# GpSimd makes the low parts of three more weight units of the input projections

## The edit

Units up to 8 are split in both layers: one more in layer 0 (unit 8), two more in layer 1 (units 7 and 8). ScalarE makes their high parts as for the others. Their low parts are made by GpSimd, which does so between the sample taps of conformer tiles 2 and 3, and VectorE leaves them out. VectorE waits on `lo_split` ahead of the next low part that it makes itself.

```diff
-SPLIT_IN = [range(1, 8), range(1, 7)]
+SPLIT_IN = [range(1, 9), range(1, 9)]
+POOL_LOW = [range(8, 9), range(7, 9)]
...
                 for c in range(CT):
+                    if c == CT - 1:
+                        for i in POOL_LOW[l]:
+                            s = in_split(l, i)
+                            pool.wait_ge(hi_split, s + 1)
+                            pool.wait_ge(lo_split, s)
+                            pool.tensor_tensor(wlo[s % NSPLIT][:, :], raw[unit_of(s) % NRAW][:, :],
+                                               whi[s % NSPLIT][:, :].bitcast(F32), ALU.subtract).then_inc(lo_split, 1)
                     bank, use, _ = tiles[(("in", l), CONF_UNITS[c], 0)]
...
-                    if i + LEAD in SPLIT_IN[l]:
+                    if i + LEAD in SPLIT_IN[l] and i + LEAD not in POOL_LOW[l]:
                         split_lo(in_split(l, i + LEAD))
...
                     if i == 3:
+                        dve.wait_ge(lo_split, S_AFTER[l])
                         split_lo(S_AFTER[l])
```

## What the kernel has to compute

```python
for layer in range(DEPTH):                                  # DEPTH = 2
    mod = (jax.nn.silu(c) @ w_ada[layer] + b_ada[layer])[:, None, :]
    shift1, scale1, gate1, shift2, scale2, gate2 = jnp.split(mod, N_MOD, axis=-1)
    h = rms_norm(x, g_norm1[layer]) * (1 + scale1) + shift1
    proj = h @ w_in[layer]                                  # the input projection
    qkv_in, z, b_raw, a_raw, glu_u, glu_g = jnp.split(proj, [o1, o2, o3, o4, o5], axis=-1)
    o_a, buf_a, s_a = gdn_mixer(qkv_in, z, b_raw, a_raw, ...)   # causal conv of 4 taps, chunked delta rule
    o_b, buf_b = conformer_conv(glu_u, glu_g, ...)              # causal depthwise conv of 31 taps
    x = x + gate1 * (jnp.concatenate([o_a, o_b], axis=-1) @ w_out[layer])
    h = rms_norm(x, g_norm2[layer]) * (1 + scale2) + shift2
    f = swiglu(...) if layer % 2 == 0 else moe_swiglu(...)      # dense, then top-2-of-8 experts
    x = x + gate2 * f
```

## Baseline

| | |
|---|---|
| time, median of 3 runs | 1755.4 us (1755.38 to 1758.68) |
| the profiled execution's own time, its span | 1753.83 us, 1751.1 us |
| TensorE matmul busy | 1707.0 us (97%) |
| VectorE busy | 1370.3 us (78%) |
| ScalarE busy | 1036.3 us (59%) |
| GpSimd busy | 82.3 us (5%) |
| chain of work that ended last | TensorE 90%, VectorE 7% |
| input projection with its mixer: layer 0, layer 1 | near 40 to 250 us, near 500 to 720 us |

### Its profile

One profiled execution on the slowest core, in us unless ns is written; L12 is line 12 of the kernel. 1 busy time (PEld: TensorE's weight loads), 2 busy tenths in 40 slices (PEclk: granted clock), 3 DMA queues, 4 the chain that ended last, 5 costly groups with the idle time before them and its releaser, 6 DMA issues.

```text
span 1751.1 us, 25384 instructions
## 1 busy us (share of the span) xinstructions
PE 1707.0 (97%) x9412; PEld 1431.6 (82%) x9412; DVE 1370.3 (78%) x1628; ACT 1036.3 (59%) x991; POOL 82.3 (5%) x97
## 2 busy tenths in 40 slices
PE   6999999999999999799999999999999999999998
PEld 3878979999978698578888888888888888888886
DVE  2799465554359973788898898988988988988998
ACT  3445424443333643177777777777767777777776
POOL 0113100000011130100000000000000000000000
PEclk9999999999999999799999999999999999999999
DMA  9885047444377501389999999999999999999997
GB/s 384 332 307 191 26 176 310 160 158 164 145 287 287 215 25 46 114 307 342 362 350 356 357 365 345 363 364 342 368 356 353 365 355 345 380 342 364 355 364 283
DMA packets 73385, 499.49 MB, mean 285 GB/s; under 512 B 8096, under 2 KB 8224, under 8 KB 15296
## 3 DMA queue, kind: packets, MB, share of 16 engines
q1 hardware_dynamic: 69728, 481.17, 72.9%
q0 software_dynamic: 3552, 16.87, 2.5%
HBM read 485.96 MB, written 12.05 MB: 284 GB/s over the span
## 4 chain that ended last, share of the span: by engine, by line
PE 90%; DVE 7%; DMA 1%; issue 1%; ACT 0%; SPq 0%; DVEq 0%; ACTq 0%
PE ps L2285 17%; PE ps L2286 17%; PE ps L2287 17%; PE ps L1733 5%; PE ps L1735 5%; PE ps L1734 5%; PE ps L2087 4%; PE ps L1916 3%; DVE yc L1145 2%; PE ps L1744 2%; PE ps L2262 1%; PE ps L2229 1%; DMA raw<-units 1%; PE ps L1824 1%; PE ps L1839 1%; PE ps L1837 1%
## 5 line engine op out<-in xcount | busy, mean ns | idle before, releaser
L1075 DVE TENSOR_TENSOR wlo<-raw,whi 128x2048 fp32r<-128x2048 f32 x383 | 874.4, 2292 | 177.8 <-ACT whi L691 176.9
L691 ACT ACTIVATE whi<-raw 128x2048 fp32r<-128x2048 f32 x384 | 736.6, 1918 | 257.6 <-PE ps L2287 203.4
L2285 PE MATMUL ps<-whi,ht_hi 128*128 128x512 f32 x896 | 355.1, 396 | 1.6 <-DVE ht_lo L1624 1.6
L2286 PE MATMUL ps<-wlo,ht_hi 128*128 128x512 f32 x896 | 349.4, 390 | 0.0
L2287 PE MATMUL ps<-whi,ht_lo 128*128 128x512 f32 x896 | 349.4, 390 | 0.0
L2287 PEld LDWEIGHTS ps<-whi,ht_lo 128*128 128x128 f32 x896 | 168.2, 188 | 35.9
L2285 PEld LDWEIGHTS ps<-whi,ht_hi 128*128 128x128 f32 x896 | 168.3, 188 | 34.7 <-issue 1.9
L2286 PEld LDWEIGHTS ps<-wlo,ht_hi 128*128 128x128 f32 x896 | 168.5, 188 | 31.5
L2285 PE MATMUL ps<-whi,at_hi 128*128 128x512 f32 x448 | 175.1, 391 | 0.0
L2286 PE MATMUL ps<-wlo,at_hi 128*128 128x512 f32 x448 | 174.4, 389 | 0.0
L2287 PE MATMUL ps<-whi,at_lo 128*128 128x512 f32 x448 | 174.4, 389 | 0.0
(11 more groups left out here) (351 smaller groups left out, 1997.3 us busy)
## 6 DMA issues: line engine op xcount, KB each, us to landing
raw<-units SPq DMA_DIRECT2D x447, 1024.0 KB, 7.0
raw<-units SPq DMA_DIRECT2D x16, 512.0 KB, 5.9
sst<-gdn_in POOLq DMA_DIRECT2D x8, 512.0 KB, 6.6
gdns_out<-sst POOLq DMA_DIRECT2D x8, 512.0 KB, 4.3
qst_out<-qpad POOLq DMA_DIRECT2D x2, 1890.0 KB, 10.8
cst_out<-cpad POOLq DMA_DIRECT2D x2, 1116.0 KB, 13.1
x<-x_in SPq DMA_DIRECT2D x1, 1152.0 KB, 9.0
y_out<-hf SPq DMA_DIRECT2D x2, 576.0 KB, 2.9
```

Of the source, the lines that this page charges most:

```text
L691: act.activation(whi[s % NSPLIT][:, :], raw[u % NRAW][:, :], ACT.Copy).then_inc(hi_split, 1)
L1075: dve.tensor_tensor(wlo[s % NSPLIT][:, :], raw[unit_of(s) % NRAW][:, :], whi[s % NSPLIT][:, :].bitcast(F32), ALU.subtract).then_inc(lo_spl ...
L2285: mm(ps[:, bank, :], a_hi[:, a], whi[u % NSPLIT][:, w], start=(first and i == 0), stop=False)
L2286: mm(ps[:, bank, :], a_hi[:, a], wlo[u % NSPLIT][:, w], start=False, stop=False)
```

## On the chip

Run time went up by 0.72%.

The changed kernel takes 1769.74 us (median of 6 runs) against 1756.41 us in the same comparison: a ratio of 1.0072, with a 95% interval of 1.005 to 1.0093. It is slower by about 0.7%. The profiled execution took 1773.3 us with a span of 1771.5 us; that of before took 1753.83 us with a span of 1751.1 us, so the two traces lie 20.4 us apart, further than the medians (13.3 us).

A forecast was written before the change was run, and what follows sets the result against it. VectorE, slowed by GpSimd's subtractions, was taken to set the end in layer 1 through its second modulation. 7 us (layer 1) + 2 (layer 0), less about 1, gave 8 us: 1763.5 us, range 1757 to 1769.

The forecast's parts named there:

- The direction: Whole kernel: slower by over 0.2% given 0.82, within 0.2% 0.13, faster by over 0.2% 0.05.
- TensorE's gain from the split: Projections: a split unit takes 6.6 us instead of 7.8 us, 4 us in all; in layer 1 it only lengthens a wait.
- The hidden stall: Layer 1, unit 7: TensorE waits from 561.4 to about 571 for GpSimd's low part, hidden under VectorE's delay.
- by that rate an estimated 7 us of GpSimd and 3.5 us lost on VectorE: Each unit's subtraction of 2048 elements a partition, at the rate of GpSimd's four products: 7 us GpSimd, 3.5 us VectorE.
- less about 1 for a rate that is lower on contiguous operands: Correction to the sum of both layers: about 1 us off the 7 + 2 us.
- Layer 1 was put at 7 us: Layer 1, two units: VectorE's modulation comes near 599 instead of 591.8; cost 7 us, set by VectorE.
- Layer 0 was put at 2 us: Layer 0, unit 8: modulation moves from 133.3 to 136.8; cost about 2 us.
- 0.9 us in hand: Layer 0: TensorE had some 0.9 us in hand against the later modulation.
- nothing later gives time back: Behind the wait for the modulation TensorE runs on without gaps, so the loss is not recovered.

The follow-up runs named there:

- a second comparison: The changed kernel run again without edit, on one chip beside the kernel before (1757.54 us): 1769.08 us, ratio 1.0067.

## Review

### Why the prediction was right about the sign and short in the size

**The main cause.** GpSimd's subtraction of one unit (128 x 2048 elements) does not run beside VectorE, it stops it: one VectorE tap of 0.475 us took 4.84 us while GpSimd subtracted one unit in 4.69 us. VectorE sets the end of both input projections, since TensorE waits for its second modulation there. That came 4.35 us later in layer 0 (one unit) and 8.5 us later in layer 1 (two units, counted from that layer's start), 12.9 us together. In layer 0 TensorE had 0.7 us of it in hand, so 12.2 us reach it; the medians differ by 13.3 us, and by 11.5 us in a second comparison. That the sum lies between the two is in part chance, since TensorE's clock adds some us in some runs (below). With the subtractions alone, put into the kernel before without splitting anything more, the kernel still lost 8.0 us (VectorE 3.3 us for each of three shorter subtractions). The Trainium skill says, in SBUF — State Buffer, section "Summary: rules for kernel authors", that where a VectorE instruction has two SBUF inputs and a GpSimd operation reads SBUF, the second one to issue is fully blocked until the first finishes. The trace agrees: 4.84 us instead of 0.475 us.

**The direction.** The prediction was slower, because shorter matmuls are worth nothing where TensorE waits anyway, and because GpSimd's work slows VectorE. Both held. TensorE's gain from the split, 1.2 to 1.5 us a unit, does not show in the time: with the same units split and VectorE making the low parts the kernel was still 5.9 us slower than before.

**The hidden stall.** The prediction said that TensorE would wait for GpSimd's low part of unit 7 in layer 1, by 9.6 us (from 561.4 to 571), and that this would cost nothing, as VectorE's delay covers it. TensorE waited 7.1 us there, since the subtraction was shorter than supposed. With that subtraction made earlier the wait fell to 2.1 us, the median stayed at 1768.9 us, against 1769.1 us, and TensorE's way through the layer, from its rate matmul to the q and k work, took 88.9 us instead of 89.2 and 90.0 us: right but for 0.4 to 1.1 us.

**The term that was mis-sized.** The step that failed is "by that rate an estimated 7 us of GpSimd and 3.5 us lost on VectorE" for a unit, with "less about 1 for a rate that is lower on contiguous operands". The rate was taken from GpSimd's four short products (992 elements in 3.50 us), beside which VectorE was slowed and not stopped (six conv steps 4.53 us instead of 2.81 us, 1.7 us lost). One long subtraction of 2048 elements took 4.7 us of GpSimd, not 7 us, and 4.35 us of VectorE, not 3.5 us. So GpSimd was faster by the element than in the products (2.3 ns instead of 3.5 ns), but VectorE's loss was greater (2.1 ns instead of 1.7 ns): VectorE stood for nearly the whole of the long operation, and for half of the short ones. The step carried over a slowdown where there was a full stop, and the correction by 1 us, which no run bears out, had the wrong sign. Whether the length or the contiguous operands make the difference is not shown. Layer 1 was put at 7 us and measured 8.5 us. Layer 0 was put at 2 us, though the prediction's own numbers, 3.5 us less 0.9 us in hand, give 2.6 us; the wait there cost 3.6 us. With 8.5 us, 3.6 us and no correction the sum is 12.1 us in place of 8 us. A further 1.0 us of the miss lies in the kernel before, whose median was 1755.4 us in three runs and 1756.4 us in six.

**The term that was left out.** In layer 0 the q and k work behind the last sums began 5.4 us later (142.62 before, 147.99 after), not 2 us. The wait for the modulation gave about 3.6 of them: 4.35 us less some 0.7 us that TensorE had in hand (before, its last two sums began near 134.0; now they began at 137.68). The rest came after the wait: TensorE's clock was granted at 0.87 of full speed from 137 to 150 us, where the trace before shows 1.00, and the 32 matmuls of unit 10 took 8.61 us instead of 7.92 us. The prediction's "nothing later gives time back" was right, but it had not counted that TensorE runs at its lower level of 1.2 GHz for a while behind some of its waits. In the trace of the changed kernel this happened again at the start of layer 1 (0.75 over 13.4 us, behind DMA waits of 0.53 and 1.42 us; the trace before has waits of 0.22 and 1.40 us there and kept 1.00). In another execution of the same kernel both stretches were granted 1.00, the q and k work of layer 0 began 3.6 us late, the wait alone, and the span was 6.8 us shorter. There the lower level came on the sums ahead of the wait (four matmuls 3.07 us instead of 1.98 us), where it cost nothing. The trace before shows the effect as well: behind layer 1's wait of 4.28 us the 32 matmuls of unit 10 took 8.99 us, not 7.92 us. The runs of the changed kernel lie between 1764 and 1774 us, and a range up to 1769 us just missed their median.

**What stays open.** Which of the waits is followed by the lower clock differs from run to run, and the runs do not show why. Nor do they show why subtracting one tile from itself took 3.84 us where two tiles took 4.69 us.

### What to carry to other kernels

Before work is moved from VectorE to GpSimd, look for a place where both already run: if one VectorE instruction grows by the length of a GpSimd one, the work is not moved but paid for on both, here 4.35 us of standing still instead of 2.2 us of doing it. The operation looked at should be of the kind and length of the one to be moved: four short GpSimd products cost VectorE 1.7 us of their 3.50 us, the long subtraction 4.35 us of its 4.69 us. Ask first which engine's wait ends last in the stage: shortening TensorE's matmuls where it waits for VectorE lengthens a wait, and anything that slows VectorE there is paid in full. A large new wait in the table of waits is not a cost by itself; 5 us of one was taken away here by an earlier subtraction, and TensorE came through the layer only 0.4 to 1.1 us sooner.

### What the runs showed of the hardware that was not expected

The standing still goes in both directions. With the subtraction of unit 7 moved ahead of the sample products, it was issued during the first of thirteen VectorE taps: it took 9.36 us and the taps 5.23 us, as without it. In the changed kernel a subtraction issued just before a tap took 4.69 us and the tap 4.84 us. The Trainium skill says, in SBUF — State Buffer, section "Who interferes with whom", that issue order, not the shape of the operation, decides who blocks. The traces agree only in part: in a second trace of the changed kernel a subtraction that was also issued during a tap let that tap end and held the next one for 4.83 us, while here twelve more taps, all begun after it, ran first. The runs do not show what makes the difference.

Nor was it only instructions with two tile inputs that stood: in the kernel with the earlier subtraction, a TENSOR_SCALAR of 128 x 256 f32 (one tile input, its two scalars one value per partition) took 4.69 us under layer 0's subtraction, and 0.40 us without one.
